# Forgetting attention: its weights turned by a product with a diagonal of inverse sums, instead of scaled in place and transposed

**Trace summary.** How to read it: one execution, slowest core, us unless ns; L and a number is a source line. 1 busy time by engine, 2 the same in 40 slices (tenths; PEclk the granted TensorE clock), 3 DMA queues, 4 the chain that set the end, 5 groups by cost and what they waited for, 6 DMA issues and landing times. The chain is left out here.

```text
span 2118.9 us, 26981 instructions
## 1 busy us (share of the span) xinstructions
PE 1813.1 (86%) x10160; PEld 1457.6 (69%) x10168; DVE 1214.6 (57%) x1800; ACT 951.7 (45%) x1452; POOL 704.3 (33%) x384
## 2 busy tenths in 40 slices
PE   4999998788994999998279999887989849999970
PEld 4888976556883777777268899574668737777750
DVE  4431246766426788886464212775663278888855
ACT  4212345345212777775222122643552137777741
POOL 2000001300001899997110000031000029999953
PEclk9999999999995999999689999998899869999995
DMA  7111110040005899996541111000401179999936
GB/s 242 40 60 41 41 41 2 1 169 1 30 40 213 319 363 373 371 359 215 227 123 40 60 41 61 1 1 0 169 1 47 43 262 365 366 365 361 359 131 251
DMA packets 124223, 328.35 MB, mean 155 GB/s; under 512 B 31160, under 2 KB 54968, under 8 KB 121536
## 3 DMA queue, kind: packets, MB, share of 16 engines
q1 hardware_dynamic: 105376, 293.04, 37.9%
q0 software_dynamic: 18720, 33.60, 4.3%
HBM read 306.61 MB, written 54.56 MB: 170 GB/s over the span
## 5 line engine op out<-in xcount | busy, mean ns | idle before, releaser
L2108 DVE TENSOR_TENSOR w_low<-w_raw,w_high 128x2048 fp32r<-128x2048 f32 x130 | 376.3, 2927 | 117.7 <-ACT w_high L2034 117.6
L2034 ACT ACTIVATE w_high<-w_raw 128x2048 fp32r<-128x2048 f32 x192 | 362.8, 1914 | 52.8 <-DMA w_raw<-in_expert_w_up_dram 39.8
L1864 POOL TENSOR_TENSOR w_low<-w_raw,w_high 128x2048 fp32r<-128x2048 f32 x62 | 285.9, 4612 | 45.5 <-ACT w_high L2034 44.3
L1962 PE MATMUL banks<-w_high,xT_hi 128*128 128x512 f32 x512 | 215.4, 421 | 21.4 <-issue 14.9
L1232 POOL MEMSET Cg<- 128x512 f32 x2 | 1.0, 524 | 632.5 <-POOLq L163 632.5
L196 POOL TENSOR_SCALAR ssq<-ssq 128x1 f32<-128x1 f32 x56 | 17.8, 318 | 571.1 <-ACT over L1563 448.2
L1963 PE MATMUL banks<-w_high,xT_lo 128*128 128x512 f32 x512 | 205.0, 400 | 0.0
L1964 PE MATMUL banks<-w_low,xT_hi 128*128 128x512 f32 x512 | 204.4, 399 | 0.0
L475 PE MATMUL banks<-h_hi,w_hi 128*128 128x512 f32 x448 | 179.4, 400 | 10.6 <-DVE h_lo L598 8.0
L476 PE MATMUL banks<-h_lo,w_hi 128*128 128x512 f32 x448 | 177.4, 396 | 0.0
L477 PE MATMUL banks<-h_hi,w_lo 128*128 128x512 f32 x448 | 177.4, 396 | 0.0
(11 more groups left out here) (327 smaller groups left out, 4009.6 us busy)
## 6 DMA issues: line engine op xcount, KB each, us to landing
w_raw<-in_expert_w_gate_dram SPq DMA_DIRECT2D x128, 512.0 KB, 5.7
w_raw<-in_expert_w_up_dram SPq DMA_DIRECT2D x128, 512.0 KB, 14.0
w_raw<-in_expert_w_down_dram SPq DMA_DIRECT2D x64, 1024.0 KB, 16.1
w_ring<-in_w_in_dram SPq DMA_DIRECT2D x18, 1024.0 KB, 5.3
y_rows_in<-y_rows SPq DMA_DIRECT2D x16, 1024.0 KB, 9.2
x_saved<-x_res SPq DMA_DIRECT2D x16, 512.0 KB, 10.3
x_res<-x_saved SPq DMA_DIRECT2D x2, 4096.0 KB, 13.5
wo<-in_w_out_dram SPq DMA_DIRECT2D x2, 4096.0 KB, 23.3
```

Of the source, the lines that this page charges most:

```text
L1864: nc.gpsimd.tensor_tensor(low[:, n % RAW, :], raw[:, n % RAW, :], high[n % HIGH][:], ALU.subtract).then_inc(low_pool, 1)
L1962: nc.tensor.matmul(out, hi, w_hi[:, :, c, :], start=(part == 0 and c == 0), stop=False)
L2034: nc.scalar.activation(high[n % HIGH][:], raw[:, n % RAW, :], ACT.Copy).then_inc(high_set, 1)
L2108: nc.vector.tensor_tensor(low[:, n % RAW, :], raw[:, n % RAW, :], high[n % HIGH][:], ALU.subtract).then_inc(low_dve, 1)
```

**Timings so far.**

- time, median of 3 (lowest to highest): 2127.56 us (2120.46 to 2128.98)
- profiled execution: own time, span: 2120.84 us, 2118.9 us
- busy over the span: PE, PEld, DVE, ACT, POOL: 86%, 69%, 57%, 45%, 33%
- 300 to 308 us of the span (`attend_fox`, layer 0): PE, DVE, ACT busy: 7.90, 7.79, 6.29 us of 8
- 324 to 332 us (the same stage, later tiles): PE, DVE, ACT busy: 7.38, 5.23, 5.44 us of 8
- granted clock, 292 to 300 us; 300 to 356 us: 0.57; 1.00

**Task.**

```python
def block_attention(q, k, v, allowed, log_decay=None):
    ...
    for i in range(seq // Q_BLOCK):                       # Q_BLOCK = 128
        q0, q1 = i * Q_BLOCK, (i + 1) * Q_BLOCK
        s = jnp.einsum('bhqd,bhkd->bhqk', q[:, :, q0:q1], k[:, :, :q1]).astype(jnp.float32) * scale
        if log_decay is not None:
            s = s + (log_decay[:, :, q0:q1, None] - log_decay[:, :, None, :q1])
        ...
        s = jnp.where(allowed(tq, tk), s, -jnp.inf)
        p = jax.nn.softmax(s, axis=-1).astype(v.dtype)
        outs.append(jnp.einsum('bhqk,bhkd->bhqd', p, v[:, :, :q1]))
    return jnp.concatenate(outs, axis=2)

def forgetting_attention(p, forget_bias):
    q, k, v, f_logit = jnp.split(p, [GROUP_WIDTH, 2 * GROUP_WIDTH, 3 * GROUP_WIDTH], axis=-1)
    log_f = jax.nn.log_sigmoid((f_logit + forget_bias).astype(jnp.float32))
    cum = jnp.cumsum(log_f, axis=1).transpose(0, 2, 1)
    out = block_attention(split_heads(q, FOX_HEADS), split_heads(k, FOX_HEADS),
                          split_heads(v, FOX_HEADS), frame_causal, cum)
    return merge_heads(out)
```

**Patch.** The scaling of a row by its inverse sum is left out. In its place VectorE writes a 128x128 diagonal, the identity times the inverse sums, into one of four new buffers, and the transpose of each block becomes a matrix product of the block with this diagonal, which turns and scales it at once. A wait is added so that a diagonal isn't overwritten before the turn four units earlier has read it.

```diff
+        diag = st.sb("diag_fox", [P, 4, P])
...
                         for b in range(m):
-                            last = nc.tensor.transpose(k.ps[:, 4 + g % 2, b * P:(b + 1) * P],
-                                                       probs[:, u % 8, (b0 + b) * P:(b0 + b + 1) * P], k.c("ident"))
+                            last = nc.tensor.matmul(k.ps[:, 4 + g % 2, b * P:(b + 1) * P],
+                                                    probs[:, u % 8, (b0 + b) * P:(b0 + b + 1) * P], diag[:, u % 4, :],
+                                                    start=True, stop=True)
                         last.then_inc(p_turned, 1)
...
-                def normalise(u):
+                def invert(u):
 
                     dve.wait_ge(exped, u + 1)
                     t = total[:, u % 4:u % 4 + 1]
                     nc.vector.reciprocal(t, t).then_inc(inv, 1)
                     dve.wait_ge(inv, u + 1)
-                    r = probs[:, u % 8, 0:keys(u)]
-                    nc.vector.tensor_scalar(r, r, t, None, ALU.mult).then_inc(normed, 1)
+                    if u >= 4:
+                        dve.wait_ge(p_turned, of_pair[u // 2 - 1])
+                    nc.vector.tensor_scalar(diag[:, u % 4, :], k.c("ident"), t, None, ALU.mult).then_inc(normed, 1)
...
-                        normalise(2 * p - 2)
-                        normalise(2 * p - 1)
+                        invert(2 * p - 2)
+                        invert(2 * p - 1)
```

**Forecast.** TensorE was taken to bound forgetting attention; second instructions add 4.4 + 0.3 us in tiles 0 to 3 and 9.2 us in tiles 4 to 7, together 14 us a layer: 2127.6 + 28 = 2155 us, 2143 to 2163 in 8 of 10 cases.

**Effect.** Change in run time: +1.3%.

| | before | after |
|---|---|---|
| time, median (lowest to highest) | 2126.35 us (2120.46 to 2128.98), 4 runs | 2154.93 us (2151.12 to 2157.89), 4 runs |
| profiled execution: own time, span | 2120.84 us, 2118.9 us | 2157.02 us, 2155.1 us |
| forgetting attention, layer 0, first score to last weigh | 67.53 us | 81.93 us |
| the same, layer 1 | 67.52 us | 81.61 us |

The ratio is 1.0134, with a 95% interval of 1.0121 to 1.0148: slower by 28.6 us. The two stages are longer by 14.4 and 14.1 us, 28.5 us together, which is the whole difference of the medians. The profiled spans differ by 36.2 us, because the stretch between the two stages, where the code is the same, took 980.29 us after the change and 971.27 us before it.

A forecast was written before the change was run, and what follows sets the result against it.

The forecast's parts named there:

- TensorE bounds the stage, and VectorE's saving buys nothing: Forgetting attention: TensorE sets the pace from the third query tile on; shrinking VectorE's 64 scalings buys almost nothing.
- The saving itself: VectorE in forgetting attention: each of 64 scalings should lose roughly 0.3 us by shrinking to a fixed 128 columns.
- The price of a product: Turn on TensorE: a product takes two instructions, a turned block one; the second costs the same 0.11 us again.
- The length of one instruction: Turn on TensorE: eight blocks take 1.04 us, less 0.27 us for the last, giving 0.11 us a block.
- the four later tiles: Tiles 4 to 7: added 0.99, 1.10, 1.21 and 1.32 us a pair, two pairs a tile, 9.2 us a layer.
- The first four tiles: Tiles 0 to 3: no wait in their turns; 40 blocks add 4.4 us, plus about 0.3 us at low clock.
- The wait for ScalarE: Mid-turn wait of 0.73 us for a bank: it stays, as the first four blocks fill the bank 0.44 us later.
- The strongest way to the other side: Turn on TensorE: second instruction almost free or swallowed by ScalarE's wait, giving 2126 us; within 0.5% had chance 0.07.

**Why the prediction was right, and which of its sizes were off.**

The kernel became slower because TensorE sets the pace of the forgetting attention and the change doubles its instructions there: a transposed f32 block is one matmul instruction with one load, an ordinary f32 product of the same block is two of each. With only the transpose replaced by a product with the identity, and VectorE's scaling left as it was, the kernel took 2152.57 us against 2126.57 us; with only the diagonals written and the transpose kept it took 2126.55 us. The first is the whole slowdown (2154.93 us with both parts), the second is none of it. Both stages together grew by 28.5 us, from 67.5 us each to 81.9 and 81.6 us, and the median by 28.6 us.

*TensorE bounds the stage, and VectorE's saving buys nothing.* Right. With 7 us less of VectorE's work in each stage and the transpose kept, the stages took 67.57 and 67.61 us against 67.53 and 67.52 us. This holds even for the early tiles, where before the change VectorE was busy 7.79 us of 8: TensorE was busy 7.90 of the same 8, so its sequence of score, turn, weigh had only 0.10 us of gap. The saving itself was put at 0.3 us a row; VectorE's busy time in a stage fell from 48.8 to 42.3 us, which is 0.2 us for each of 32 rows. The term had no weight in the sum.

*The price of a product was read from a neighbour.* The weigh step, an f32 product in the same stage, has 288 products and 576 instructions, and the turn had 288 instructions for 288 blocks. The forecast took a product of a block to be two instructions of the turn's length. It is: 576 after the change, and one lasts 0.121 us before as after. The Trainium skill advises in "Perfetto Trace Analysis", section Transposes: "Ensure logical transpose operations use transpose, as opposed to a standard matmul." The trace agrees with the advice: 0.98 us as transposes against 1.94 us as products for eight blocks. The Trainium skill's page "TensorE: Matmul & The Clock Gate", section Terms, puts transpose mode at four times faster for FP32; the measured factor of these 128x128 blocks is two, and the measurement decides.

*The length of one instruction was a little off.* The forecast took 0.11 us, by subtracting the modelled length of the last matmul (0.27 us) from a group's 1.04 us and dividing by the seven left. The distance from the start of the turn to the start of the next step gives 0.98 / 8 = 0.12 us, and needs no modelled end. So the four later tiles, those of five to eight blocks a row, grew by 10.0 us a layer and not by the 9.2 us forecast: a pair of the fifth tile by 1.12 us instead of 0.99.

*The first four tiles were a little too dear.* The forecast had 4.4 us for their 40 blocks and 0.3 us more for the low clock; they grew by 4.4 us in layer 0 and 4.1 us in layer 1. At 0.12 us the blocks make 4.8 us, and part of that went into waits of up to 0.34 us for VectorE's maxima, which TensorE had there before and no longer had. The forecast saw no such wait from the third tile on; layer 1 has one of 0.27 us in the third tile.

*How close the number came is in part luck.* The two errors, 0.8 us too little and 0.3 to 0.6 us too much a layer, partly cancel: 14.0 us a layer forecast, 14.4 and 14.1 us measured. The forecast also started from 2127.6 us, where the kernel before has a median of 2126.35 us now. So 2155 us for 2154.93 us is closer than the working was, and single executions after the change range over 6.8 us.

*The wait for ScalarE does not swallow the addition.* Right. The second unit of a pair waits until the first bank has been copied. That wait looked like 0.73 us of room, but the bank also fills later, by four blocks' extra time: the wait shrank by only 0.12 us in the fifth tile, where a pair got ten more instructions, 1.2 us. In the sixth and seventh tile it shrank by 0.23 and 0.34 us, and in the eighth no wait was left. That is the part it does swallow: 144 more instructions of 0.121 us are 17.4 us a layer, the waits for ScalarE fell from 4.8 to 2.4 us, and the stage grew by 14.4 us. The forecast had this part in its sum, as it charged a pair of these tiles for four blocks of the first unit and all of the second alone.

*The strongest way to the other side* had the second instruction cost almost nothing. With the product moving 64 columns instead of 128 the instruction still took 0.118 us, so it isn't the moved data that fills it. The weigh step has 64 stationary columns instead of 128 under the same 128 moving ones, and its instruction takes 0.064 us. The Trainium skill's page "TensorE: Matmul & The Clock Gate", section LDWEIGHTS (loading the stationary operand), gives columns / 1.2 in ns for a load, independent of rows; for 128 columns an estimate by that page is 107 ns. The distance from one instruction to the next in the trace, 0.118 to 0.121 us, lies 10 to 13% above it; the loads' own records last 0.192 us in the median and overlap. That the load sets the length is thus what both comparisons point to, but it isn't shown: no run with fewer stationary columns in the turn was made.

**What to carry to other kernels.**

Before you fold a scaling into a transpose by way of a diagonal, count instructions: find an ordinary product of the same type in the trace and compare its instruction count with its products. In f32 the fold costs a second matmul and a second load for each 128x128 block on TensorE, to save VectorE one pass over the row, so it should pay only where VectorE, and not TensorE, sets the pace; no such stage was measured.

Two engines that are both over 95% busy in a window are not both the bound: look at which of them has gaps with a releaser. Here 7 us less work on VectorE left the stage as long as it was. And a wait in the middle of a sequence is not slack for work put ahead of it, if what it waits for starts from the same work; only work behind that start can fill it.

**What the runs showed of the hardware that was not expected.**

With half the moving columns the kernel became slower, 2166.58 us against 2154.93 us; its four executions, 2160.28 to 2175.54 us, were all slower than the four after the change. In both layers of both kernels the granted clock fell to 0.50 (1.2 GHz) soon after the barrier ahead of the stage, where TensorE had waits of 0.5 us between short matmuls, and with half the moving columns it rose to 1.00 (2.4 GHz) later than with the full product: at about 314 us of the span instead of 299 us in layer 0, and in layer 1 at about 1376 us, 19 us into the stage, instead of some 9 us into it. TensorE had no idle time in the rows of the low stretch behind these waits. With the product alone, in layer 0, the clock was low for some 3 us, until about 296 us, instead of some 7 us, and the stage was 1.5 us shorter. The differences at the head of a stage thus came to 1.5 to 5 us a layer, as much as a small change; that the fewer moving columns kept it low was seen in both layers of one kernel, and its cause was not isolated.
